# A mixer between two projections, turned from features on partitions to tokens on partitions

### Which function is being tuned?

```python
proj = jnp.einsum('bsd,de->bse', xn, w_in)
qk, v_m, o_pre, if_pre, u_g, v_g = jnp.split(proj, cuts, axis=-1)
qk = jax.nn.silu(causal_depthwise_conv(qk, conv_qk))        # q, k: 4 heads of 128
h_m = mlstm_chunkwise(q, k, vm, i_pre, f_pre)               # gated linear attention
h_m = jax.nn.sigmoid(o_pre) * h_m
y_m = head_rms(h_m) * g_mlstm_out                           # norm over the 128 of a head

u = jax.nn.gelu(u_g)
vg = rms_norm(jax.nn.gelu(v_g), g_gmlp_v)
mix = jnp.einsum('gts,bnsgc->bntgc', w_spatial * tri, vb) + b_spatial.T[:, :, None]
gated = u * mix                                             # 8 groups of 64, blocks of 128 tokens
y_g = head_rms(gated) * g_gmlp_out                          # norm over the 64 of a group
y = jnp.concatenate([y_m, y_g], axis=-1)
return jnp.einsum('bse,ed->bsd', y, w_out)
```

### What was edited?

The gate `u` and the output gate come out with tokens on partitions as well. The spatial mixing moves into the projections (after unit 10), all eight groups at once, and the gating, its sums of squares and its root follow during unit 11, as reductions along the free side. In the head loop the weights are the stationary operand and `vm` gets a column of ones behind each head, so that one product of 129 columns gives numerator and denominator with tokens on partitions. The head's sum of squares is a reduction of VectorE. The rows are turned by TensorE at the very end, and the gains are applied while `u_hi` and `u_lo` are written from PSUM. The first of the two passes over the residual rows after the experts is left out.

```diff
@@ TensorE
-                if n in (4, 5, 10, 11):
+                if n >= 4:
...
+                if n == 10:
+                    pe.wait_ge(vg_ready, TB)
+                    pe.wait_ge(wsp_ready, 1)
+                    for h in range(H1):
+                        for g in range(2):
+                            group = 2 * h + g
+                            mm = nc.tensor.matmul(bank[4 + h][:, g * 256:g * 256 + 256],
+                                                  cols(par1, P1_COLS, "w_sp")[:, group * P:group * P + P],
+                                                  vg[:, :, group * 64:group * 64 + 64], start=True, stop=True)
+                        mm.then_inc(mix_ready, 1)
...
                 pe.wait_ge(s_weighted, 3 * h + 3)
                 if h:
-                    pe.wait_ge(yg_ready, h)
-                    pe.wait_ge(ym_ready, h)
-                for j in range(TB):
-                    nc.tensor.matmul(bank[4][:, j * P:], vm[:, j, h * P:h * P + P], dec[:, j, j * P:],
-                                     start=j == 0, stop=j == TB - 1)
-                for j in range(TB):
-                    nc.tensor.matmul(bank[5][:, j * P:], ones, dec[:, j, j * P:], start=j == 0, stop=j == TB - 1)
-                nc.tensor.matmul(bank[6][:], sel[0:H1, h * P:h * P + P], e_neg_m[0:H1, :], start=True, stop=True) \
-                    .then_inc(num_ready, 1)
+                    pe.wait_ge(z_ready, h)
+                else:
+                    pe.wait_ge(gated_ready, H1)
+                for b in range(TB):
+                    for j in range(b + 1):
+                        at = (b % 2) * VH
+                        mm = nc.tensor.matmul(bank[4 + b // 2][:, at:at + VH], dec_at(j, b * P, b * P + P),
+                                              vm[:, j, h * VH:h * VH + VH], start=b % 2 == 0 and j == 0,
+                                              stop=b % 2 == 1 and j == b)
+                mm.then_inc(num_ready, 1)
                 if h + 1 < H1:
                     scores(h + 1)
...
+                pe.wait_ge(gated_scaled, TB)
+                if h:
+                    pe.wait_ge(yg_ready, h)
                 for b in range(TB):
...
+                    mm = nc.tensor.transpose(bank[7][:, b * P:b * P + P], ug[:, b, h * P:h * P + P], ident)
+                mm.then_inc(gate_turned, 1)
+                pe.wait_ge(z_scaled, h + 1)
+                if h:
+                    pe.wait_ge(ym_ready, h)
                 for b in range(TB):
...
+                    mm = nc.tensor.transpose(bank[6][:, b * P:b * P + P], z[:, b], ident)
+                mm.then_inc(z_turned, 1)
...
-            residual_first(True)
-            residual_first(False)
+            for c in (0, 1, 2, 3, 4, 7, 5, 6):
...
+                for b in range(TB):
+                    nc.tensor.matmul(of_block(c, b), res[:, b, c * P:c * P + P], ident, start=b == 0, stop=False)
@@ ScalarE
+                    if q == 22:
+                        act.wait_ge(gated_ready, H1)
+                        for b in range(TB):
+                            nc.scalar.activation(gate_sq[b][:], ug[:, b], ACT.Square).then_inc(gated_sq, 1)
+                    if q == 23:
+                        act.wait_ge(gated_arg, GATED_ARG)
+                        nc.scalar.activation(gate_root[:], gate_sum[:], ACT.Sqrt).then_inc(gated_root, 1)
                     nc.scalar.activation(dst, src, f).then_inc(in_act, 1)
...
+                if h >= 2:
+                    mixed_hi(h - 2)
                 if h:
...
+                    act.wait_ge(z_ready, h)
+                    nc.scalar.activation(z_sq[:], z[:], ACT.Square).then_inc(z_squared, 1)
+                    act.wait_ge(gate_turned, GATE_TURNED + h)
+                    nc.scalar.activation(u_hi[:, 3 + h], bank[7][:], ACT.Copy, scale=cols(par1, P1_COLS, "g_gm")[:, h - 1:h]) \
+                        .then_inc(yg_hi, 1)
+                    act.wait_ge(z_arg, h)
+                    nc.scalar.activation(z_root[:], z_sum[:], ACT.Sqrt).then_inc(z_rooted, 1)
+            mixed_hi(H1 - 1)
@@ VectorE
+            def head_output(h):
+                dve.wait_ge(num_ready, h + 1)
...
+                for i in range(2):
+                    last = nc.vector.tensor_tensor(z[:, 2 * i:2 * i + 2], halves[i][:, :, 0:P],
+                                                   so[:, 2 * i:2 * i + 2, h * P:h * P + P], ALU.mult)
+                last.then_inc(z_ready, 1)
...
+            def scale_output(h):
+                dve.wait_ge(z_squared, h + 1)
+                chain(nc.vector.tensor_reduce(z_sum[:], z_sq[:], AX.X, ALU.add))
+                nc.vector.scalar_tensor_tensor(z_sum[:], z_sum[:], 1.0 / P, z_part[:], ALU.mult, ALU.add).then_inc(z_arg, 1)
+                dve.wait_ge(z_rooted, h + 1)
+                chain(nc.vector.reciprocal(z_root[:], z_root[:]))
+                nc.vector.tensor_tensor(z[:], z[:], z_root[:].unsqueeze(2).to_broadcast([P, TB, P]), ALU.mult) \
+                    .then_inc(z_scaled, 1)
...
             for h in range(H1 + 1):
                 if h < H1:
                     decay_exponents(h)
+                if h == 0:
+                    scale_gates()
                 if h:
                     head_output(h - 1)
+                if h >= 2:
+                    mixed_lo(h - 2)
                 if h < H1:
                     weigh_scores(h)
-                    gate_mixed(h)
                 if h:
-                    norms(h - 1)
+                    gate_lo(h - 1)
+                    scale_output(h - 1)
+            mixed_lo(H1 - 1)
```

More of the change, by code:

```diff
@@ L159, in build, with dec_at @@
         qk = place("qk", [KC, T], at_b)
[L160 to L163, removed]
+        so = place("so", [TB, HALF], at_b + 8 * KB2)
+        ug = place("ug", [TB, HALF], at_b + 12 * KB2)
+        VH = P + 1
+        vm = place("vm", [TB, H1 * VH], at_b + 16 * KB2)
+        at_vg = at_b + 16 * KB2 + TB * H1 * VH * 4
+        vg = place("vg", [TB, HALF], at_vg)
+        dec = place("dec", [3 * T + P], at_vg + 4 * KB2)
+        def dec_at(j, first, last):
+            return dec[:, j * (T - P) + first:j * (T - P) + last]
         junk = place("junk", [D], at_b + 20 * KB2)
-        dec = place("dec", [TB, T], at_b + 24 * KB2)
         wif_hi = place("wif_hi", [KC, P], at_b + 24 * KB2, F32R)
@@ L170, in build @@
         r_f, r_i, r_e, r_sum = [place(f"row{n}", [T], at_a2 + (2 + n) * KB2) for n in range(4)]
[L171 to L175, removed]
+        z, z_sq = [place(name, [TB, P], at_a2 + row * KB2) for name, row in (("z", 2), ("z_sq", 4))]
+        gate_sq = [place(f"gate_sq{b}", [HALF], at_a2 + row * KB2) for b, row in enumerate((2, 4, 5, 7))]
+        g_col, e_col = [place(name, [TB, H1], at_a2 + 6 * KB2 + at) for name, at in (("g_col", 0), ("e_col", 512))]
+        gate_sum, gate_root = [place(name, [TB, NG], at_a2 + 6 * KB2 + at) for name, at in (("gate_sum", 576), ("gate_root", 704))]
+        z_sum, z_bound, z_part, z_root = [place(f"z_small{n}", [TB], at_a2 + 6 * KB2 + 832 + 32 * n) for n in range(4)]
         small = place("small", [16, TB], at_a2 + 6 * KB2 + 64)
@@ L398, in build @@
                                                              sem("dec_ready"), sem("s_weighted"))
[L399 to L410, removed]
+        num_ready, z_ready, z_squared, z_arg, z_rooted, z_scaled, z_turned, ym_hi, ym_ready = [
+            sem(n) for n in ("num_ready", "z_ready", "z_squared", "z_arg", "z_rooted", "z_scaled", "z_turned", "ym_hi", "ym_ready")]
+        mix_ready, gated_ready, gated_sq, gated_scaled, yg_hi, yg_ready = [
+            sem(n) for n in ("mix_ready", "gated_ready", "gated_sq", "gated_scaled", "yg_hi", "yg_ready")]
+        gated_arg, GATED_ARG = rows_ready, 2
+        gated_root, GATED_ROOT = soft_log, 2
+        gate_turned, GATE_TURNED = gates_ready, 1
         res1_ready = sem("res1_ready")
@@ L625, in _ @@
                         mm.then_inc(in_ready if m == 0 else unit_used, 1)
-            pe.wait_ge(rows_ready, 1)
-            for b in range(TB):
-                mm = nc.tensor.transpose(bank[4][:, b * H1:b * H1 + H1], r_i[0:H1, b * P:b * P + P], ident[0:H1, 0:H1])
+                if n == 10:
[8 more added lines that the diff above has]
+                        mm.then_inc(mix_ready, 1)
+            pe.wait_ge(rows_ready, 1)
+            pe.wait_ge(em_ready, 1)
+            pe.wait_ge(gated_ready, 1)
+            for n, row in enumerate((r_i, e_neg_m)):
+                for b in range(TB):
+                    at = (n * TB + b) * H1
+                    mm = nc.tensor.transpose(bank[4][:, at:at + H1], row[0:H1, b * P:b * P + P], ident[0:H1, 0:H1])
             mm.then_inc(g_turned, 1)
@@ L648, in scores @@
                 mm.then_inc(s_ready, 1)
[L650 to L660, removed]
             scores(0)
-            mixing(0)
-            pe.wait_ge(em_ready, 1)
             for h in range(H1):
@@ L684, in _ @@
-                pe.wait_ge(gated_sq, h + 1)
```

(125 more changed lines are left out.)

56 lines of the change are left out of this document (10 added, 46 removed).

### What does the profiler show before the change?

How to read it: one execution, slowest core, us unless ns; L and a number is a source line. 1 busy time by engine, 2 the same in 40 slices (tenths; PEclk the granted TensorE clock), 3 DMA queues, 4 the chain that set the end, 5 groups by cost and what they waited for, 6 DMA issues and landing times.

```text
span 2335.0 us, 26002 instructions
## 1 busy us (share of the span) xinstructions
PE 2108.1 (90%) x10288; PEld 1556.0 (67%) x10288; DVE 899.2 (39%) x1130; ACT 672.4 (29%) x858; POOL 367.1 (16%) x354
## 2 busy tenths in 40 slices
PE   6998846877777779999989999999999999999999
PEld 5886732322223227888867888887788987888887
DVE  5424340000000005676765342334775334333332
ACT  3434220000000003666644221223222323221222
POOL 0000002000000000555541110111343101100100
PEclk9998877999999999999999999999999999999999
DMA  5220245999999994112112222222212322222220
GB/s 202 91 90 1 80 185 219 422 421 422 421 421 421 421 421 187 72 55 73 55 61 91 91 90 99 99 91 108 91 73 91 141 76 90 91 90 93 94 103 36
DMA packets 57640, 378.09 MB, mean 162 GB/s; under 512 B 8944, under 2 KB 9040, under 8 KB 13904
## 3 DMA queue, kind: packets, MB, share of 16 engines
q1 hardware_dynamic: 51120, 363.02, 39.4%
q0 software_dynamic: 6432, 13.83, 1.6%
HBM read 370.99 MB, written 15.26 MB: 165 GB/s over the span
## 4 chain that ended last, share of the span: by engine, by line
PE 65%; DMA 18%; DVE 8%; issue 5%; ACT 3%; POOL 1%; SPq 0%; DVEq 0%; ACTq 0%; POOLq 0%
PE bank L554 18%; PE bank L556 18%; PE bank L555 18%; DMA moe_w<-weights_in 17%; PE bank L789 3%; PE bank L766 2%; DVE o_tmp L2163 1%; DVE w_lo L1716 1%; POOL k_rot L2551 1%; DVE k_dec L2139 1%; PE bank L1192 1%; PE bank L860 1%; PE bank L869 1%; PE bank L970 1%; PE bank L672 1%
## 5 line engine op out<-in xcount | busy, mean ns | idle before, releaser
L554 PE MATMUL bank<-u_hi,w_hi 128*128 128x512 f32 x1216 | 488.1, 401 | 0.7 <-issue 0.7
L555 PE MATMUL bank<-u_lo,w_hi 128*128 128x512 f32 x1216 | 480.4, 395 | 0.0
L556 PE MATMUL bank<-u_hi,w_lo 128*128 128x512 f32 x1216 | 480.1, 395 | 0.0
L1716 DVE TENSOR_TENSOR w_lo<-raw,w_hi 128x2048 fp32r<-128x2048 f32 x96 | 231.6, 2413 | 299.4 <-ACT w_hi L1243 299.1
L766 PE MATMUL bank<-moe_w,xe 128*64 128x512 f32 x1088 | 260.9, 627 | 90.8 <-DMA moe_w<-weights_in 89.6
L554 PEld LDWEIGHTS bank<-u_hi,w_hi 128*128 128x128 f32 x1216 | 228.1, 188 | 57.0 <-issue 3.5
L555 PEld LDWEIGHTS bank<-u_lo,w_hi 128*128 128x128 f32 x1216 | 228.2, 188 | 55.5 <-issue 2.4
L556 PEld LDWEIGHTS bank<-u_hi,w_lo 128*128 128x128 f32 x1216 | 227.9, 187 | 55.9
L766 PEld LDWEIGHTS bank<-moe_w,xe 128*64 128x64 f32 x1088 | 90.9, 144 | 260.0 <-issue 259.8
L1243 ACT ACTIVATE w_hi<-raw 128x2048 fp32r<-128x2048 f32 x96 | 183.6, 1912 | 270.7 <-PE bank L556 269.9
L554 PE MATMUL bank<-w_hi,u_hi 128*128 128x256 f32 (+1 forms) x512 | 154.6, 302 | 7.9 <-issue 5.7
(11 more groups left out here) (424 smaller groups left out, 2871.8 us busy)
## 6 DMA issues: line engine op xcount, KB each, us to landing
moe_w<-weights_in SPq DMA_DIRECT2D x204, 1024.0 KB, 25.2
raw<-weights_in SPq DMA_DIRECT2D x128, 1024.0 KB, 4.8
y_pairs<-pair_rows SPq DMA_DIRECT2D x4, 1024.0 KB, 8.8
res<-x_in SPq DMA_DIRECT2D x1, 2048.0 KB, 7.8
token_rows<-xn POOLq DMA_DIRECT2D x1, 2048.0 KB, 7.0
v_rows<-vals SPq DMA_DIRECT2D x2, 1024.0 KB
vals<-v_rows SPq DMA_DIRECT2D x2, 1024.0 KB, 7.5
out<-out_tile SPq DMA_DIRECT2D x4, 512.0 KB, 2.6
```

The costliest lines, as they stand in the source:

```text
L554: nc.tensor.matmul(out_ap, a_hi, b_hi, start=first, stop=False)
L555: nc.tensor.matmul(out_ap, a_hi, b_lo, start=False, stop=False)
L556: return nc.tensor.matmul(out_ap, a_lo, b_hi, start=False, stop=last)
L1716: nc.vector.tensor_tensor(w_lo[:, n % 2], raw[:, n % RAW], w_hi[:, n % 2].bitcast(F32), ALU.subtract) \
```

### What were the times without the change?

| | before |
|---|---|
| time, median of 3 runs | 2331.9 us (2331.62 to 2338.06) |
| profiled execution: its own time / its span | 2336.96 us / 2335.0 us |
| mean granted clock of TensorE | 0.971 |
| TensorE busy (share of span) | 2108.1 us (90%) |
| VectorE busy | 899.2 us (39%) |
| ScalarE busy | 672.4 us (29%) |
| the chain that ended last, by engine | PE 65%, DMA 18%, DVE 8%, issue 5%, ACT 3% |

### Did it help?

The kernel now needs 0.65% less time.

The changed kernel takes 2320.43 us (median of 5 runs, 2318.31 to 2321.7) against 2337.91 us for the kernel before, measured beside it (5 runs, 2331.62 to 2339.13). The ratio is 0.9935, with a 95% interval of 0.9922 to 0.9948: faster by 0.65%, some 15 us. The two profiled executions differ by as much, 2335.0 - 2319.8 = 15.2 us of span.

What follows compares the result with a forecast made beforehand. The head loop was taken as one serial chain through TensorE, VectorE and ScalarE, no engine full. It saves 13.5 us, the clock loses 1.5, the residual pass gains about 1.5: 2318.5 us, 8 times in 10 between 2311 and 2327.

Steps and rivals of the forecast that it cites:

- The loop: Head loop: a head's period falls from 19.9 to about 16 us, and the last head takes 11.5 us.
- The terms that it listed for a head: Head loop: products, spread of the maximum, exponents and exp, VectorE passes, small instructions, turning of rows; about 14.5 to 18 us.
- ten products: Head loop, per head: 10 products with new weights, 2.3 us at full clock, up to 4.5 at half.
- the norms' products: Head loop: sums of squares by products with ones and spreading of inverse roots by the identity leave the chain; no separate size.
- Ahead of the loop: Before the head loop: added mixing and gates' work moves the first numerator from 179.55 to near 186 us.
- The mixing: Ahead of the head loop: eight mixing products are added, about 3.5 us.
- The gates' statistics and scaling: Ahead of the head loop: VectorE passes of 0.7 us and ScalarE passes of 0.63 us, about 3 us on the path.
- The output projection: At its start: TensorE enters the output projection with a lower clock, 1.5 us lost.
- The residual pass: After the experts: the pass left out is half of 14.49 us, but the pairs land late; about 1.5 us of gain remain.
- the two terms of 1.5 us with opposite signs: Lower clock entering the output projection, 1.5 us lost; first pass over the residual rows left out, about 1.5 us gained.

### Why was the prediction right, and where steps of it missed?

**The main cause.** The kernel became faster because the products that summed the attention weights, spread the sums over all partitions and spread the bound left the serial path of the four heads. In the kernel before, they stood between each head's numerator and the next head's exponents, 2.16 + 1.05 = 3.2 us a head (L675 and L676 of the kernel before). With these five products put back into the changed kernel, where nothing reads them, the output projection started 11.6 us later (the change had brought it forward by 14.7), and the time was 1.0016 (1.0005 to 1.0027) of the kernel before: all of the gain was gone. With the same products taken out of the old kernel alone, its layout otherwise kept, it took 0.9909 (0.9888 to 0.9931) of the time before, and the stretch from its first numerator to the output projection 65.5 us instead of 79.9; the whole change gave 0.9935 (0.9922 to 0.9948). Of the 23.2 us that its trace is shorter, 6.7 arose behind the experts, where the two kernels are the same, and are not shown to come from these products.

**The rest of the change about pays for itself.** With the five products in both, the changed layout still needs less from ScalarE's copy of the last projection to the start of the output projection: 256.35 - 177.83 = 78.5 us against 87.6 before, 9.1 us less. Most of that is spent ahead of it: the copy of the last projection comes 5.9 us later, of which 3.45 us are the eight mixing products, some 0.6 us the projections in the other orientation, 0.2 us the gates' root, and 1.5 us had been lost before any changed instruction ran. Those 1.5 us point to chance: of three kernels that keep the old projections, two (the gates left out of the loop; the five products left out) also ran at a granted clock of 0.91 in the stretch from 20 to 40 us, where the kernel before had 1.00, and reached the copy 1.7 and 1.4 us later than it; the third (the head's norm left out) had 1.00 and was 0.3 us later. Of the 3.2 us left, 1.9 are there at the end of the experts, and the time of the changed kernel with the five products, 1.0016 of before, shows nothing of them.

**Why the other parts bring little alone.** With the mixing, the gating and the groups' norm left out of the old loop, the time was 1.0015 (1.0001 to 1.0029) of before; with the head's norm left out instead, 1.0000 (0.9988 to 1.0012). The two norms ran side by side, so the one hides the other: with the gates out the chain of waits led over the head's norm, with the head's norm out over the gates'. And in both kernels TensorE was granted a lower clock from the first numerator to the output projection, 0.73 and 0.77 instead of 0.81. Without the gates' part it was 0.71 and 0.69 in the two stretches from 220 and from 240 us that were granted 1.00 and 0.98 before, and the numerators, 2.4 us each in two of four heads before, took 4.1 to 4.2. Without the head's norm all but the first took 4.6. That less work lowers the clock is no rule here: without the sums and the bound TensorE had 14 us less to do in the loop, was granted 0.79, and every numerator took 2.4. What the column of ones replaced differs in that its products stood where both paths join. The Trainium skill, "VectorE: DVE Perf Modes", section "Why `tensor_reduce` can't reduce along partition axis", says that VectorE streams along the free side and cannot reduce across partitions. The trace fits: sums over partitions were products with ones, and with tokens on partitions the head's sum of squares is a VectorE reduction of 0.68 us; no run here shows VectorE trying the other.

**The loop: right.** The prediction took a head from 19.9 to about 16 us and the last head to 11.5; measured were 16.5, 15.4 and 16.1, and 10.5. The terms that it listed for a head add to 13.9 to 17.8 us and not, as it says, to 14.5 to 18; the 16 stands within both. Its ten products of 2.3 to 4.5 us took 3.3 to 4.7. In the first of the three periods one thing ran otherwise: behind the spread of the maximum the path waited for the next scores, 4.58 us at the lower clock, and not for the exponents and the `exp`, 3.9 us. The prediction named the spread denominator and the bound among what leaves the path, but gave the norms' products as much room; the runs show that the former carry the gain.

**Ahead of the loop: a term mis-sized, and the sum right by luck.** The first numerator was forecast near 186 us and began at 186.24. The mixing was put at 3.5 us and took 3.45. The gates' statistics and scaling were put at 3 us on the path. They cost about 1 us: the root, 0.23 us, stood ahead of the last projection's copy, and the first numerator was 6.7 us late where that copy was 5.9. The rest of the 3 us was made up by the projections' 0.6, which the forecast had not named, and by the 1.5 us that were lost before the change acts.

**The output projection: a term mis-sized.** A loss of 1.5 us from a lower clock at its start was forecast. In the kernel before, too, its products ran at 0.43 us each near the start, at the lower level, before reaching 0.23. The stage takes 47.4 us instead of 46.6, a loss of 0.8 us; of the lead of 14.7 us at its start 14.2 are left at the end of the experts.

**The residual pass: a step that missed.** About 1.5 us of gain was forecast from leaving out the first of the two passes over the residual rows, half of 14.49 us. With the pass put back the stage from the last expert product to the last product of the pairs took 28.8 us, without it 29.5. The wait for the landing of the experts' pairs was seen in advance, but not that TensorE, idle in it, would fall to a granted clock of 0.50 (the 1.2 GHz level) and begin the pairs' products there. The Trainium skill, "TensorE: Matmul & The Clock Gate", section "HAM oscillation — how this bites in real kernels", describes this pattern: a wait on a transfer between bursts of products puts the clock back, and the next burst begins cold. The trace agrees, with 0.98, 0.50 and 0.54 in the three stretches from 880 to 892 us.

**The total.** Forecast were 13.5 us off the 2331.9 us of before, 2318.5; measured 2320.43, beside 2337.91 for the kernel before. In the traces the lead is 14.7 us at the start of the output projection, where 13.5 were forecast, 13.5 us behind the products of the pairs, and 15.2 us at the end; the last 1.7 us came in stages that the change does not touch. That the total came so close is in part luck: the 1.5 us lost before the change acts, the gates' term that was too large, the two terms of 1.5 us with opposite signs that both came out otherwise, and those last 1.7 us about cancel.

### What carries over to other kernels?

In a serial loop over heads, look first at what stands on the one stretch that all side paths share, here between a product and the next exponents: 3.2 us there were worth 11 to 14 us over four heads, while whole side branches were worth nothing when removed alone. A sum over weights can ride in the product that already reads them, as a column of ones, if the layout puts the result where VectorE can use it. And products that seem useless may be filling a wait and holding TensorE's clock, as the pass over the residual rows did: before removing such products, look whether products on the path follow the wait.

### What did the runs show of the hardware that was not expected?

Less work for TensorE in a serial loop can cost as much as it saves: without the gates' products each numerator took 4.1 to 4.2 us, where two of four had taken 2.4. It need not: without the five products of sums and bound all four took 2.4. No run shows what decides between the two. In the changed kernel TensorE was busy for 5.50 of the 10 us from 180 us on, with a wait of 4.5 us ahead of the first numerator; the granted clock was then 0.56 in the stretch from 190 to 200 us, and the first spread of a maximum (L657) took 2.00 us where later ones took 1.06 and 1.19.
